# Last mixer of a two-block transformer: key-choosing rounds at a stride of 2.25 slots, attention jobs of the first block at slots 94 to 109

## The edit

The 48 rounds stood at every 1.95th slot from 66 to 157; they now stand at every 2.25th, from 66 to 171. The jobs stood at every 7th slot from 84 on; those of block 0 now start at 94, 99, 104 and 109, and the others at 116, 123, ... 193, with the last drain at 200, so the last twelve come four slots later than before. The test for a job's slot reads a table instead of dividing. The work itself is the same.

The last round of block 1 stands at slot 99 (95 before) and the first maximum that needs it at 118 (114); for block 2 at 135 (126) and 146 (142); for block 3 at 171 (157) and 174 (170). The retention's pieces and the splitting of weights keep their slots: the split at every slot with remainder 2 by 16 (82, 98, 114, ...), the reciprocals over a whole tile at 150, 165, 192 and 203.

```diff
--- before.py
+++ after.py
@@ -114,8 +114,9 @@
 STAT_AT = SLOTS + 5
 KV_AT = 2 * SLOTS + 4
 INDEX_AT = [52, 54, 58, 60, 62, 64, 66, 68, 70, 72, 74, 76]
-DSA_AT, DSA_STRIDE = 84, 7
-ROUND_AT = [66 + 39 * r // 20 for r in range(48)]
+DSA_STARTS = [94, 99, 104, 109] + [116 + 7 * n for n in range(13)]
+DSA_SLOT = {s + r: (n, r) for n, s in enumerate(DSA_STARTS) for r in range(5)}
+ROUND_AT = [66 + 9 * r // 4 for r in range(48)]
 RV_AT = [129, 130, 177, 178]
 RET_AT = [134, 137, 140, 143, 149, 152, 155, 158, 180, 182, 184, 186, 191, 193, 195, 197]
 RET_LAST_AT = [146, 161, 188, 199]
@@ -1084,7 +1085,7 @@
                     if n % 4:
                         ret_values(n - 1)
                     ret_scores(n)
-                q, r = divmod(g - DSA_AT, DSA_STRIDE)
+                q, r = DSA_SLOT.get(g, (-1, -1))
                 if r == 0 and 1 <= q <= 16:
                     dsa_transposes(q - 1, 0)
                 if r == 1 and 0 <= q < 16:
```

## What the kernel has to compute

```python
def second_block(x, ...):
    hn = rms_norm(h, mix_norm_pre[l])
    proj = hn @ w_in[l]
    rq, rk, rv, rg, aq, ak, av, iq, ik, iw = split_columns(proj)
    ...
    ret_out = retention(rq, rk, rv, rg)
    att_out = dsa_attention(aq, ak, av, iq, ik, iw)
    mixed = jnp.concatenate([ret_out, att_out], axis=-1) @ w_out[l]
...
def dsa_attention(q, k, v, qi, ki, wi):
    k_sel = min(TOPK_MAX, S // 4)          # 128
    ...
    def block_fn(args):                    # a block of 128 queries
        rel = jax.nn.relu(jnp.einsum('bthe,bse->bths', qib, ki))
        iscore = jnp.einsum('bths,bth->bts', rel, wib).astype(jnp.float32)
        iscore = jnp.where(causal[None], iscore, -jnp.inf)
        _, sel = lax.top_k(iscore, k_sel)
        ...
        logits = jnp.einsum('bthd,btkd->bhtk', qb, k_g).astype(jnp.float32) * d ** -0.5
        logits = jnp.where(valid[:, None], logits, -1e30)
        p = jax.nn.softmax(logits, axis=-1).astype(v.dtype)
        return jnp.einsum('bhtk,btkd->bthd', p, v_g)
```

## Where the time went without the edit

| | |
|---|---|
| time, median of 3 runs | 1819.21 us (1819.13 to 1819.86) |
| the profiled execution's own time; its span | 1819.52 us; 1817.7 us |
| mean granted TensorE clock | 0.989 |
| TensorE busy (PE) | 1765.9 us, 97% |
| VectorE busy (DVE) | 1029.6 us, 57% |
| ScalarE busy (ACT) | 707.8 us, 39% |
| GpSimd busy (POOL) | 172.1 us, 9% |
| chain that ended last | PE 88%, DVE 8%, ACT 2%, issue 1%, POOL 1% |

### One profiled run, no edit

The page is one execution under the profiler, slowest core; times in us unless marked ns, Lnnn a source line. Parts: engine busy times, 40 slices in busy tenths (PEclk is TensorE's granted clock), DMA queues, the critical chain, the costliest instruction groups (busy, mean ns, idle before and its releaser), DMA issues.

```text
span 1817.7 us, 21121 instructions
## 1 busy us (share of the span) xinstructions
PE 1765.9 (97%) x8106; PEld 1404.2 (77%) x8106; DVE 1029.6 (57%) x1287; ACT 707.8 (39%) x1095; POOL 172.1 (9%) x128
## 2 busy tenths in 40 slices
PE   7999799999999999999999999989999899999997
PEld 6887588888888878778888888756557778888886
DVE  6998664433444555654424444559856677537753
ACT  5655532212233344332212323465564444324431
POOL 0010010000000100110000004471200200000001
PEclk9999999999999999999999999999999999999998
DMA  5210322322232311132312231523112122322221
GB/s 181 70 47 28 99 94 101 115 95 83 102 118 78 124 70 53 65 105 103 127 70 93 92 127 70 153 73 116 50 62 70 70 93 101 119 70 92 101 96 47
DMA packets 28052, 164.63 MB, mean 91 GB/s; under 512 B 4511, under 2 KB 5675, under 8 KB 11596
## 3 DMA queue, kind: packets, MB, share of 16 engines
q1 hardware_dynamic: 25088, 158.11, 24.7%
q10 hardware_dynamic: 2892, 5.55, 1.0%
HBM read 156.28 MB, written 4.47 MB: 88 GB/s over the span
## 4 chain that ended last, share of the span: by engine, by line
PE 88%; DVE 8%; ACT 2%; issue 1%; POOL 1%; DMA 0%; DVEq 0%; SPq 0%; ACTq 0%; POOLq 0%
PE PS L620 26%; PE PS L622 26%; PE PS L621 26%; PE PS L726 1%; PE PS L727 1%; PE PS L725 1%; DVE W_lo L1821 1%; DVE WK L2266 1%; DVE SSUM L2307 1%; DVE TOP L2264 1%; PE PS L1045 1%; ACT W_hi L1154 1%; POOL ISC L1765 1%; PE PS L1056 1%; DVE PS L2443 0%
## 5 line engine op out<-in xcount | busy, mean ns | idle before, releaser
L620 PE MATMUL PS<-H_hi,W_hi 128*128 128x512 f32 x1600 | 641.6, 401 | 18.3 <-DVE H_lo L1801 14.0
L622 PE MATMUL PS<-H_hi,W_lo 128*128 128x512 f32 x1600 | 626.1, 391 | 0.0
L621 PE MATMUL PS<-H_lo,W_hi 128*128 128x512 f32 x1600 | 625.6, 391 | 0.0
L1154 ACT ACTIVATE W_hi<-W_raw 128x2048 fp32r<-128x2048 f32 (+2 forms) x130 | 262.6, 2020 | 674.2 <-PE PS L622 674.2
L620 PEld LDWEIGHTS PS<-H_hi,W_hi 128*128 128x128 f32 x1600 | 301.9, 189 | 105.1 <-issue 41.2
L1821 DVE TENSOR_TENSOR W_lo<-W_raw,W_hi 128x2048 fp32r<-128x2048 f32 (+2 forms) x130 | 331.2, 2548 | 59.5 <-ACT W_hi L1154 59.1
L622 PEld LDWEIGHTS PS<-H_hi,W_lo 128*128 128x128 f32 x1600 | 301.5, 188 | 64.6
L621 PEld LDWEIGHTS PS<-H_lo,W_hi 128*128 128x128 f32 x1600 | 302.2, 189 | 59.5 <-issue 1.2
L620 PE MATMUL PS<-HID_hi,W_hi 128*128 128x512 f32 x640 | 250.3, 391 | 7.5 <-DVE HID_lo L1962 7.4
L622 PE MATMUL PS<-HID_hi,W_lo 128*128 128x512 f32 x640 | 249.7, 390 | 0.0
L621 PE MATMUL PS<-HID_lo,W_hi 128*128 128x512 f32 x640 | 249.7, 390 | 0.0
(11 more groups left out here) (289 smaller groups left out, 1522.0 us busy)
## 6 DMA issues: line engine op xcount, KB each, us to landing
W_raw<-in_inp SPq DMA_DIRECT2D x13, 1024.0 KB, 4.8
W_raw<-in_pw SPq DMA_DIRECT2D x11, 1024.0 KB, 4.8
W_raw<-in_gu0a SPq DMA_DIRECT2D x11, 1024.0 KB, 4.8
W_raw<-in_gu0b SPq DMA_DIRECT2D x11, 1024.0 KB, 4.8
W_raw<-in_gu1a SPq DMA_DIRECT2D x11, 1024.0 KB, 4.8
W_raw<-in_gu1b SPq DMA_DIRECT2D x11, 1024.0 KB, 4.8
W_raw<-in_gu2a SPq DMA_DIRECT2D x11, 1024.0 KB, 4.8
W_raw<-in_gu2b SPq DMA_DIRECT2D x11, 1024.0 KB, 4.8
```

Source lines behind the costliest of these rows:

```text
L620: nc.tensor.matmul(dst[:], wh, x_hi[:, k, :], start=(k == first), stop=False)
L621: nc.tensor.matmul(dst[:], wh, x_lo[:, k, :], start=False, stop=False)
L622: return nc.tensor.matmul(dst[:], wl, x_hi[:, k, :], start=False, stop=(k == last))
L1154: nc.scalar.activation(W_hi[b][:, 0:n], W_raw[b][:, 0:n], ACT.Copy).then_inc(w_hi, 1)
```

## On the chip

The kernel now needs 0.58% more time.

The changed kernel takes 1829.68 us (median of 4 runs, 1829.03 to 1830.82), the kernel before 1819.17 us beside it: 10.5 us or 0.58% slower (ratio 1.0058, 95% interval 1.0042 to 1.0074). The profiled execution took 1830.82 us.

A forecast was written before the change was run, and what follows sets the result against it. TensorE was taken as the bound, except where it waits for VectorE. First wait 1 us worse, about -3.5 and -1 gained, +1 and +1 lost: about -1.5 us, giving 1817.5 us, within 1811 to 1823.

The forecast's parts named there:

- first job's wait: At the first attention job TensorE's transposes wait 5.20 us for VectorE; predicted to stay, at 6 us, 1 worse.
- The second wait: TensorE idle 2.6 us at 1297 to 1303 us behind a 3.27 us reciprocal; clearing it and its slow clock: about -3.5 us.
- Small waits in between: Small waits of TensorE between the first and second wait, predicted to go: about -1 us.
- Rounds beside the reciprocal of slot 165: VectorE's rounds now fall beside the reciprocal at slot 165, predicted to cost about +1 us.
- the strongest way to the other side: Four rounds behind slot 165's reciprocal hold up jobs at slots 165 to 179, clock falls, 1824 us; slower given 0.17.
- The last job drains into the end: The last job drains four slots later into the end of the projection, predicted to cost about +1 us.
- The sum: The prediction's total over its gains and losses in the last mixer's projection: about -1.5 us.

## Afterwards

### Why the prediction was wrong

It said 1817.5 us, within 1811 to 1823, no change; 1829.68 us were measured against 1819.17, 10.5 us slower (ratio 1.0058, interval 1.0042 to 1.0074).

**The main cause.** The later jobs fell on slots that other work already held, on two engines that run their pieces in order. The first job's start moved from slot 84 to 94, and from slot 116 on every start moved by four slots, while the retention's pieces and the low halves of the weights stayed. The largest part is on ScalarE: it takes the retention's sums out of PSUM ("the take"), and TensorE's head sums, matmuls over what was taken, wait for it.

- On ScalarE the exponentials or the scaling of a job now stand in the slots 147, 162 and 189, ahead of the take. At 147 and 162 the take stood behind pieces that waited for VectorE; at 189 the exponentials did not wait for VectorE, and the take stood behind their own 1.3 us. TensorE therefore waited 2.77, 2.90 and 1.71 us ahead of three head sums, 7.4 us where it had been 0.5. With the take put first in its slot and nothing else touched, these waits were gone and the kernel took 1824.79 us, 4.9 us less; the stage that the change touches, from the first product of the index scores to the first low half for the output projection, went from 217.8 to 210.2 us (206.0 before the change).
- On VectorE a unit's low half (2.3 us at 146 and 162, 3.14 us at 98) now stands ahead of a job's piece in the slots 98, 146 and 162; in the kernel before that was so at 114 and 130. With the low half put behind the piece as well, the wait of the first attention job's transposes fell from 6.48 to 3.43 us and the kernel took 1821.82 us (ratio to the kernel before 1.0007, 0.9997 to 1.0016), its stage 205.0 us.

The change's slots with both orders turned are thus not to be told from the kernel before. This shows the head sums' part as a cause. It shows less of the low half's: the first job's wait had been 5.20 us before the change and fell to 3.43, so part of what the second turn gave back is a gain that the change had not cost, and it offsets waits that remain. The kernel before with the low half last was not run; nor with the takes first, which had little to give there, as its head sums waited only 0.5 us. The two are not independent: the low half delays the maximum, the maximum the exponentials, and these the take. With only the low half last, the three head sums still waited 1.27, 1.55 and 1.70 us, and the kernel took 1827.28 us.

The Trainium skill states (Perfetto Trace Analysis, Tensor Engine Instruction) that ScalarE and VectorE are strict first-in first-out queues, while TensorE may pull weight loads ahead of matmuls in flight. The trace agrees for ScalarE: the first take's input was complete at 1283.10 us, and it started at 1286.40 us, when the exponentials of the attention job, with which it shares no data, were done.

**Step by step.**

- *The first job's wait stays and grows by 1 us, its transposes at 1226.3 us.* Right: 6.32 us, ending at 1226.21 us (5.20 before). What ends last was named too, the low half at slot 98, though it took 3.14 us there and not 2.3.
- *The second wait, at 1297 to 1303 us, and its slow clock go, about -3.5 us.* Wrong. Six fewer rounds behind it changed little: the weighted retention values still waited 2.04 us at 1302.58 us, where the two waits before had been 1.38 and 1.48 us, and the slow clock behind it cost 1.7 us as before. It was not a backlog that held the piece on VectorE, as VectorE had stood idle for 6.24 us up to 1292.94 us. By the timeline of the changed kernel it was what stands right ahead of the piece: the whole-tile reciprocal (3.34 us), a product (0.69), a round (1.5) and an evacuation (0.68).
- *Small waits in between go, about -1 us.* Wrong: 0.80 and 0.53 us before, 1.16 us after.
- *Rounds beside the reciprocal of slot 165, about +1 us, or 1824 us in all as the strongest way to the other side.* It did not come in the changed kernel: no wait stood there. VectorE was idle for 3.40 us ahead of that reciprocal, in a stretch in which the head sum waited, and this probably gave it the time. The mechanism is real: with the takes first it came out as 3.27 us, and with the rounds spread (to slot 169) and the jobs left where they were it was 5.42 us and the kernel took 1828.74 us. Pulling the late rounds to slot 160 did not help (1826.45 us against 1824.79 without it), as waits of 1.54, 1.09 and 2.39 us appeared ahead of them.
- *The last job drains into the end, about +1 us.* Right: the output projection waited 2.43 us for its first operand, 1.54 before.
- *Left out: the head sums, +6.9 us of waits.* This is the step that failed and decided. The sum followed VectorE's queue and took ScalarE, 39% busy over the span, for free. The slots of both were in the tables: the jobs' exponentials at start + 3, the takes at 147, 162, 189 and 200.
- *Left out: the clock behind new waits.* From 1275 to 1335 us the granted clock lacked 0.11 of one 15 us stretch before and 0.34 over four of them after, some 3.4 us more at the lower of its two levels (1.2 and not 2.4 GHz). The Trainium skill describes this cost for waits for DMA (TensorE: Matmul & The Clock Gate, HAM oscillation): a wait between bursts of matmuls brings back the slow clock, and the next burst starts slow. The trace shows it for waits for other engines, behind two of the three head sums' waits (2.77 and 2.90 us), but not behind the one of 1.71 us.

**What stays open.** The times of one kernel differ by up to 4 us from run to run. A part of this is the granted clock in code that the change does not touch. With the takes first the profiled execution reached the stage at 1176.1 us, the changed kernel's at 1173.8; up to there the clock lacked 5.1 us in the one and 3.4 in the other. Right behind the stage, from 1385 to 1395 us, it lacked 1.7 us with the takes first, and none in the changed kernel. The two profiled executions therefore differ by 3.9 us (7.6 in the stage, less 2.3 ahead of it and 1.4 behind it), and the medians by 4.9 us. Why the clock fell in one execution and not in another is not known, and it may vary so inside the stage as well, where each kernel was profiled once; the 3.4 us of slow clock are therefore less sure than the waits. Whether both orders turned are a little better or a little worse than the kernel before can't be said.

### What to carry to other kernels

When pieces are moved in a hand-made schedule, write down for every engine what stands in each new slot and in which order, also for engines that are mostly idle: an engine that runs in order passes each wait of one piece to all behind it, whatever data they use. Within a slot, put first what is ready and what the bounding engine waits for next, and last what has slack, such as weights for the unit after. Changing the order inside a slot is a cheap trial: here two such turns, with no slot moved, gave back 7.9 of the 10.5 us.

### What the runs showed of the hardware

The switch of ScalarE's function table took 1.28 us, and it started on the engine as soon as the piece ahead was done: in the changed kernel it began at 1290.67 us behind a scaling that ended at 1290.66, and the square root followed at 1291.97. It happened as often after the change as before (in the stage four loads for the exponential, four for the head sums' square root and one more), so the number of loads is no part of the loss. Waits of under 3 us can cost more than themselves: the head sum's wait of 2.77 us ended at 1287.63 us, and from 1290 to 1297 us the granted clock was 0.82; with the takes first that stretch had no such wait and the clock from 1290 to 1304 us was 0.95, where the change had 0.87. Not every wait of this size does so: with both orders turned the weighted values waited 1.89 us at 1296.31 us, and the granted clock from 1290 to 1305 us was 1.00.
